# Two-layer attention and convolution backbone: the first attention stage in three key passes, with the second key group and the gates projected inside it

### Which function is being tuned?

```python
def _layer(x, mod, norm_g, w_in, q_g, k_g, conv_w, conv_b, pool_w, pool_scale, w_out, angs, ctx_k, ctx_v):
    shift, scl, gate = jnp.split(mod, 3, axis=-1)
    xn = _rmsnorm(x, norm_g) * (1 + scl) + shift
    proj = xn @ w_in
    q, k, v, z_a, h_c, b_c, c_c, z_c, u_p, z_p = jnp.split(proj, SPLIT_IDX, axis=-1)
    q = _rmsnorm(q.reshape(B, n, N_HEADS, HEAD_DIM), q_g)
    k = _rmsnorm(k.reshape(B, n, N_KV_HEADS, HEAD_DIM), k_g)
    ...
    q = _apply_rope(q, angs)
    k_all = jnp.concatenate([_apply_rope(k, angs), ctx_k], axis=1)
    v_all = jnp.concatenate([v, ctx_v], axis=1)
    attn = _attend(q, k_all, v_all) * jax.nn.silu(z_a)
    ...
    out = jnp.concatenate([attn, conv, pool], axis=-1) @ w_out
    return x + gate * out, k, v

# mod = silu(c) @ w_ada[l] + b_ada[l]; two layers (DEPTH = 2), then a last RMS norm;
# latents attend to 2048 latent keys and 256 cached ones (18 key tiles of 128), prompts to their own 256
```

### Which lines change?

The first attention runs in three passes: over the four key tiles of the own group for pairs 0, 1, 2; then the own and the second group for pair 3 and the second group for pairs 0, 1, 2; then the ten tiles left for all four. A middle pass adds to the partial sum in SBUF, and a fourth such buffer lies in the second half of `gbc`. `KV` and `KT` of K0[1] and the four `Z` move from the opening to the first attention's stage; the normed rows of K0[1] are still made in the opening. Statistics of K0[1] come after the own group's keys and values (`KX`), the gate's weights load with those of the queries, and the sync engine issues the rows of the third and fourth group only when the weights of the queries have landed. Units of the later stages are put in a slightly different order, without work added or taken away.

```diff
+KEY_TILES = {t: tuple(4 * t[2] + i for i in range(4)) for t in K0 + K1}
+READY = {S0[0]: {kt: t for t in K0 for kt in KEY_TILES[t]}, S1[0]: {kt: K1[2] for kt in FIRST_KEYS[S1[0]]}}
...
-SEGMENTS[S0[0]] = ([(S0[0], j, FIRST_KEYS[S0[0]]) for j in (0, 1, 2)] + [(S0[0], 3, FIRST_KEYS[S0[0]] + LAST_KEYS[S0[0]])]
-                   + [(S0[0], j, LAST_KEYS[S0[0]]) for j in (0, 1, 2)])
+OWN_KEYS, NEXT_KEYS = KEY_TILES[K0[0]], KEY_TILES[K0[1]]
+SEGMENTS[S0[0]] = ([(S0[0], j, OWN_KEYS) for j in (0, 1, 2)] + [(S0[0], 3, OWN_KEYS + NEXT_KEYS)] + [(S0[0], j, NEXT_KEYS) for j in (0, 1, 2)]
+                   + [(S0[0], j, LAST_KEYS[S0[0]]) for j in (3, 0, 1, 2)])
...
-    (None, [("MA", 0, 0, 0), ("WQ", 0), ("S", K0[0]), ("S", K0[1]), ("MA", 0, 0, 1), ("MA", 0, 1, 0), ("MA", 0, 1, 1), ("MA", 0, 2, 0),
-        ("MA", 0, 2, 1), ("MT", 0, 0), ("MT", 0, 1), ("Y", K0[0]), ("MA", 0, 3, 0), ("XE", K0[0]), ("MA", 0, 3, 1), ("N", K0[0], 0), ("MT", 0, 2),
-        ("MT", 0, 3), ("N", K0[0], 2), ("N", K0[0], 1), ("N", K0[0], 3), ("Y", K0[1]), ("KX", K0[0]), ("N", K0[1], 0), ("N", K0[1], 1),
-        ("KV", K0[0], 0), ("N", K0[1], 2), ("N", K0[1], 3), ("RM", K0[1]), ("RM", K0[0]), ("KV", K0[1], 0), ("WF", 0), ("KX", K0[1]), ("XE", K0[1]),
-        ("KV", K0[1], 1), ("KV", K0[0], 1), ("KC", K0[0]), ("KC", K0[1]), ("KT", K0[0]), ("Q", S0[0], 0), ("KT", K0[1]), ("Q", S0[0], 1),
-        ("RM", S0[0]), ("QC", S0[0], 0), ("QC", S0[0], 1), ("Z", S0[0], 0), ("Z", S0[0], 1), ("RL", K0[3]), ("Z", S0[0], 2), ("Q", S0[0], 2),
-        ("QT", S0[0], 0), ("Z", S0[0], 3), ("QT", S0[0], 1), ("Q", S0[0], 3), ("QC", S0[0], 2), ("QC", S0[0], 3), ("S", K0[2]), ("QT", S0[0], 2),
-        ("S", K0[3]), ("QT", S0[0], 3), ("RL", S0[1]), ("Y", K0[2])]),
...
+    (None, [("MA", 0, 0, 0), ("S", K0[0]), ("MA", 0, 0, 1), ("MA", 0, 1, 0), ("Y", K0[0]), ("MA", 0, 1, 1), ("WQ", 0), ("MA", 0, 2, 0), ("MT", 0, 0),
+        ("MT", 0, 1), ("MA", 0, 2, 1), ("MA", 0, 3, 0), ("N", K0[0], 0), ("MT", 0, 2), ("MA", 0, 3, 1), ("MT", 0, 3), ("N", K0[0], 1),
+        ("N", K0[0], 2), ("N", K0[0], 3), ("KX", K0[0]), ("S", K0[1]), ("RM", K0[0]), ("KV", K0[0], 0), ("KV", K0[0], 1), ("KC", K0[0]),
+        ("Q", S0[0], 0), ("RM", S0[0]), ("XE", K0[0]), ("Q", S0[0], 1), ("QC", S0[0], 0), ("KT", K0[0]), ("QC", S0[0], 1), ("Q", S0[0], 2),
+        ("QT", S0[0], 0), ("QC", S0[0], 2), ("Q", S0[0], 3), ("QT", S0[0], 1), ("Y", K0[1]), ("QC", S0[0], 3), ("QT", S0[0], 2), ("N", K0[1], 0),
+        ("N", K0[1], 1), ("N", K0[1], 2), ("N", K0[1], 3), ("RL", K0[3]), ("RM", K0[1]), ("WF", 0), ("QT", S0[0], 3)]),
+    (S0[0], [("KV", K0[1], 0), ("KV", K0[1], 1), ("Z", S0[0], 0), ("Z", S0[0], 1), ("XE", K0[1]), ("KC", K0[1]), ("Z", S0[0], 2), ("Z", S0[0], 3),
+        ("S", K0[2]), ("RL", S0[1]), ("RM", K0[3]), ("KT", K0[1]), ("by", 14), ("Y", K0[2]), ("S", K0[3]), ("N", K0[2], 0), ("N", K0[2], 1),
...
-        psums = T("psums", [128, 3, 2, 4], F32)
+        psums = T("psums", [128, 4, 2, 4], F32)
...
-                    if not ends_head(a, s):
+                    if begins_head(a, s) and not ends_head(a, s):
                         e.tensor_copy(out=psums[:, j, :, :], in_=o[:, :, :, 64])
                         e.tensor_copy(out=held, in_=o[:, :, :, 0:64]).then_inc(*up("dve_o", a, s))
                         return
+                    if not ends_head(a, s):
+                        e.tensor_tensor(out=psums[:, j, :, :], in0=o[:, :, :, 64], in1=psums[:, j, :, :], op=ALU.add)
+                        e.tensor_tensor(out=held, in0=o[:, :, :, 0:64], in1=held, op=ALU.add).then_inc(*up("dve_o", a, s))
+                        return
...
                     rope_load(S0[0])
+                    weights_in(0, ("Z", ZAO, HCO))
                     rope_load(K0[2])
                 elif kind == "WF":
-                    weights_in(0, ("Z", ZAO, HCO), ("F", HCO, IN_W))
+                    weights_in(0, ("F", HCO, IN_W))
...
-            for t in K0[1:4]:
+            group_in(K0[1][2])
+            wait(("d_wiQ", 0))
+            for t in K0[2:4]:
                 group_in(t[2])
```

More of the change, by code:

```diff
@@ L208, in ends_head, with begins_head @@
     t, j, kts = SEGMENTS[a][s]
-    return whole_segment(t, j, kts) or any(x[0:2] == (t, j) for x in SEGMENTS[a][:s])
+    return not any(x[0:2] == (t, j) for x in SEGMENTS[a][s + 1:])
+def begins_head(a, s):
+    t, j, kts = SEGMENTS[a][s]
+    return not any(x[0:2] == (t, j) for x in SEGMENTS[a][:s])
 def turned_at(a):
@@ L271 @@
[L271 to L295, removed]
@@ L305 @@
[L305 to L311, removed]
-        ("QC", S1[0], 1), ("KT", K1[2]), ("Z", S1[0], 1), ("idle", 8), ("QT", S1[0], 0), ("MA", 1, 4, 0), ("Q", S1[0], 2), ("idle", 8),
-        ("MA", 1, 4, 1), ("QC", S1[0], 2), ("MT", 1, 4), ("MA", 1, 5, 0), ("QT", S1[0], 1), ("QT", S1[0], 2), ("Q", S1[0], 3), ("MA", 1, 5, 1),
-        ("QC", S1[0], 3), ("MT", 1, 5), ("idle", 1), ("Z", S1[0], 2), ("QT", S1[0], 3), ("RL", K1[3])]),
@@ new lines @@
+    (S0[0], [("KV", K0[1], 0), ("KV", K0[1], 1), ("Z", S0[0], 0), ("Z", S0[0], 1), ("XE", K0[1]), ("KC", K0[1]), ("Z", S0[0], 2), ("Z", S0[0], 3),
+        ("S", K0[2]), ("RL", S0[1]), ("RM", K0[3]), ("KT", K0[1]), ("by", 14), ("Y", K0[2]), ("S", K0[3]), ("N", K0[2], 0), ("N", K0[2], 1),
+        ("N", K0[2], 2), ("N", K0[2], 3), ("Y", K0[3]), ("KV", K0[2], 0), ("XE", K0[2]), ("KV", K0[2], 1), ("N", K0[3], 0), ("idle", 4),
+        ("RM", K0[2]), ("N", K0[3], 1), ("N", K0[3], 2), ("N", K0[3], 3), ("KV", K0[3], 0), ("CK", 0), ("XE", K0[3]), ("XH", S0[0]), ("KC", K0[2]),
+        ("H", S0[0]), ("KT", K0[2]), ("KV", K0[3], 1), ("KC", K0[3]), ("f", S0[0], "zp1"), ("RM", S0[1]), ("f", S0[0], "zp0"), ("f", S0[0], "u1"),
+        ("KT", K0[3]), ("by", 30), ("f", S0[0], "u0"), ("f", S0[0], "h0"), ("f", S0[0], "c0"), ("f", S0[0], "h1"), ("f", S0[0], "c1"),
+        ("PO", S0[0], 1), ("XH", S0[1]), ("f", S0[0], "zc0"), ("f", S0[0], "b0"), ("PO", S0[0], 0), ("f", S0[0], "zc1"), ("idle", 4),
+        ("f", S0[0], "b1"), ("MA", 0, 4, 0), ("Y", S0[1]), ("H", S0[1]), ("idle", 11), ("N", S0[1], 0), ("N", S0[1], 1), ("MA", 0, 4, 1),
+        ("N", S0[1], 2), ("N", S0[1], 3), ("Q", S0[1], 0), ("Z", S0[1], 0), ("QC", S0[1], 0), ("Z", S0[1], 1), ("Q", S0[1], 1), ("Z", S0[1], 2),
+        ("QT", S0[1], 0), ("idle", 8), ("MT", 0, 4), ("QC", S0[1], 1), ("idle", 2), ("Q", S0[1], 2), ("QT", S0[1], 1), ("Z", S0[1], 3),
+        ("Q", S0[1], 3), ("QC", S0[1], 2), ("MA", 0, 5, 0), ("MA", 0, 5, 1), ("f", S0[1], "zp1"), ("f", S0[1], "zp0"), ("QC", S0[1], 3),
+        ("MT", 0, 5), ("QT", S0[1], 2), ("QT", S0[1], 3), ("S", P0), ("f", S0[1], "u1"), ("f", S0[1], "u0"), ("f", S0[1], "h0"), ("f", S0[1], "c0"),
+        ("f", S0[1], "h1"), ("f", S0[1], "c1"), ("PO", S0[1], 1), ("f", S0[1], "zc0"), ("f", S0[1], "b0"), ("PO", S0[1], 0)]),
@@ new lines @@
+    (S0[1], [("f", S0[1], "zc1"), ("f", S0[1], "b1"), ("Y", P0), ("AT", S0[0], 2), ("N", P0, 0), ("N", P0, 1), ("N", P0, 2), ("N", P0, 3),
+        ("Q", P0, 0), ("KV", P0, 0), ("KV", P0, 1), ("Z", P0, 0), ("KC", P0), ("O", S0[0], 0, 0), ("Z", P0, 1), ("QC", P0, 0), ("O", S0[0], 0, 1),
+        ("KT", P0), ("O", S0[0], 1, 0), ("Z", P0, 2), ("Q", P0, 1), ("QT", P0, 0), ("O", S0[0], 1, 1), ("Q", P0, 2), ("QC", P0, 1), ("Z", P0, 3),
+        ("f", P0, "zp1"), ("QT", P0, 1), ("O", S0[0], 2, 0), ("Q", P0, 3), ("f", P0, "zp0"), ("QC", P0, 2), ("O", S0[0], 2, 1), ("f", P0, "u1"),
+        ("O", S0[0], 3, 0), ("QT", P0, 2), ("O", S0[0], 3, 1), ("QC", P0, 3), ("f", P0, "u0"), ("QT", P0, 3), ("f", P0, "h0"), ("f", P0, "c0"),
+        ("f", P0, "h1"), ("f", P0, "c1"), ("PO", P0, 1), ("f", P0, "zc0"), ("f", P0, "b0"), ("PO", P0, 0), ("f", P0, "zc1"), ("f", P0, "b1"),
+        ("by", 41), ("Y", S0[2]), ("RL", S0[2]), ("XH", S0[2]), ("H", S0[2]), ("N", S0[2], 1), ("N", S0[2], 0), ("N", S0[2], 2), ("N", S0[2], 3),
+        ("RM", S0[2]), ("Q", S0[2], 0), ("Q", S0[2], 1), ("Z", S0[2], 0), ("QC", S0[2], 0), ("Z", S0[2], 1), ("QC", S0[2], 1), ("by", 50),
+        ("Z", S0[2], 2), ("O", P0, 0, 0), ("Q", S0[2], 2), ("QT", S0[2], 0), ("QC", S0[2], 2), ("XH", S0[3]), ("O", P0, 0, 1), ("O", P0, 1, 0),
+        ("QT", S0[2], 1), ("O", P0, 1, 1), ("Q", S0[2], 3), ("Z", S0[2], 3), ("QC", S0[2], 3), ("f", S0[2], "zp1"), ("f", S0[2], "zp0"),
+        ("O", P0, 2, 0), ("QT", S0[2], 2), ("O", P0, 2, 1), ("O", P0, 3, 0), ("f", S0[2], "u1"), ("O", P0, 3, 1), ("QT", S0[2], 3),
+        ("f", S0[2], "u0"), ("f", S0[2], "h0"), ("f", S0[2], "c0"), ("f", S0[2], "h1"), ("idle", 3), ("f", S0[2], "c1"), ("PO", S0[2], 1),
+        ("f", S0[2], "zc0"), ("f", S0[2], "b0"), ("PO", S0[2], 0), ("f", S0[2], "zc1")]),
@@ new lines @@
+    (S0[2], [("f", S0[2], "b1"), ("AT", S0[1], 3), ("idle", 8), ("O", S0[1], 0, 0), ("Y", S0[3]), ("O", S0[1], 0, 1), ("O", S0[1], 1, 0),
+        ("N", S0[3], 0), ("N", S0[3], 1), ("O", S0[1], 1, 1), ("N", S0[3], 2), ("N", S0[3], 3), ("Q", S0[3], 0), ("RL", S0[3]), ("Z", S0[3], 0),
```

(45 more changed lines are left out.)

51 lines of the change are left out of this document (12 added, 39 removed).

### What did one profiled run look like?

One profiled execution on the slowest core, in us unless ns is written; L12 is line 12 of the kernel. 1 busy time (PEld: TensorE's weight loads), 2 busy tenths in 40 slices (PEclk: granted clock), 3 DMA queues, 4 the chain that ended last, 5 costly groups with the idle time before them and its releaser, 6 DMA issues.

```text
span 1077.3 us, 20857 instructions; the slowest of 8 cores (1070.1 to 1077.4 us)
## 1 busy us (share of the span) xinstructions
PE 875.5 (81%) x7932; PEld 426.3 (40%) x7932; DVE 539.9 (50%) x964; ACT 631.5 (59%) x792; POOL 352.0 (33%) x407
## 2 busy tenths in 40 slices
...
DMA packets 41298, 74.53 MB, mean 69 GB/s; under 512 B 8880, under 2 KB 17328, under 8 KB 41200
## 3 DMA queue, kind: packets, MB, share of 16 engines
...
## 4 chain that ended last, share of the span: by engine, by line
PE 57%; ACT 13%; DVE 11%; issue 8%; DMA 5%; POOL 4%; SPq 1%; DVEq 0%; POOLq 0%; ACTq 0%
PE pp L794 12%; PE pp L946 10%; PE pp L982 9%; ACT pt L1173 7%; PE pp L860 6%; PE pp L744 4%; PE pp L765 4%; PE pp L703 3%; DMA wo<-w_ada 2%; PE pp L660 2%; ACT junk L1043 2%; PE pp L680 2%; DMA xb<-xs 2%; DVE R L1324 2%; DVE R L1229 1%
## 5 line engine op out<-in xcount | busy, mean ns | idle before, releaser
L1173 ACT ACTIVATE pt<-pp 128x1024 bf16<-128x1024 f32 x448 | 454.7, 1023 | 251.8 <-PE pp L946 233.7
L794 PE MATMUL pp<-xn,wi 128*128 128x512 bf16 x672 | 168.7, 385 | 2.2 <-DVE mixf L1353 1.1
L946 PE MATMUL pp<-qg,kv 64*128 64x512 bf16 x576 | 118.7, 409 | 45.9 <-ACT pt L1173 43.6
L982 PE MATMUL pp<-kv,pt 128*128 128x65 bf16 x2304 | 125.1, 199 | 6.2 <-ACT pt L1173 3.1
L982 PEld LDWEIGHTS pp<-kv,pt 128*128 128x128 bf16 x2304 | 89.9, 100 | 76.9 <-issue 73.3
L1707 POOL TENSOR_TENSOR xb<-R,xb 128x512 f32<-128x512 f32 x60 | 77.3, 1293 | 93.4 <-DVE R L1443 93.2
L946 PEld LDWEIGHTS pp<-qg,kv 64*128 64x128 bf16 x576 | 27.9, 93 | 153.3 <-ACT pt L1173 92.8
L1627 POOL TENSOR_SCALAR ss<-ss 128x8 f32<-128x8 f32 x42 | 10.2, 243 | 227.7 <-DVE ss L1269 227.5
L794 PEld LDWEIGHTS pp<-xn,wi 128*128 128x128 bf16 x672 | 58.9, 99 | 57.9 <-issue 3.0
L1634 POOL TENSOR_TENSOR rs<-ss,half 128x8 f32<-128x8 f32 x42 | 70.8, 1685 | 8.7 <-POOL ss L1627 8.4
L1700 POOL TENSOR_TENSOR mixf<-R 128x512 bf16<-128x512 f32 (+1 forms) x16 | 18.4, 1152 | 158.5 <-DVE R L1406 158.5
...
## 6 DMA issues: line engine op xcount, KB each, us to landing
...
```

Source lines behind the costliest of these rows:

```text
L794: mm = first(e.matmul(banks[b], lhsT=wi[:, k, FEATS[name]:FEATS[name] + 128], rhs=xn_of(t)[:, k, :], start=(k == 0), stop=(k == 7)))
L946: mm = e.matmul(banks[st + ab], lhsT=KT[64 * ab:64 * ab + 64, kt * 128:(kt + 1) * 128], rhs=q[64 * ab:64 * ab + 64, j, :], start=True, sto ...
L982: mm = e.matmul(banks[4 + ab][:, 66 * i:66 * i + 65], lhsT=pt[:, idx % NPT, ab * 512 + i * 128:ab * 512 + (i + 1) * 128], rhs=V[:, vt, ab, ...
L1173: e.activation(out=pt[:, idx % NPT, :], in_=pp[:, st * 512:(st + 2) * 512], func=AF.Exp, scale=0.125)._wait_ge(*at("st", a, idx)).then_inc ...
```

### How long did it take before?

| what | us |
|---|---|
| median of 3 runs | 1081.34 |
| lowest and highest | 1080.52, 1084.97 |
| the profiled execution, its own time | 1079.03 |
| its span, first to last instruction of the slowest core | 1077.4 |
| spans of the eight cores | 1070.1 to 1077.4 |
| TensorE (PE) busy | 875.5 (81%) |
| ScalarE (ACT) busy | 631.5 (59%) |
| VectorE (DVE) busy | 539.9 (50%) |
| GpSimd (POOL) busy | 352.0 (33%) |
| first exponential of the attention starts at | 123.5 |
| last exponential starts at | 1049.2 |

### What was expected?

The prediction took TensorE to bound the kernel from 150 us on, and a chain of latencies the opening. Its terms, -22 + 11 + 2 + 1 = -8 us from 1081.3, gave 1073 us, range 1063 to 1082.

### What happened to the run time?

Slower: a run takes 0.71% more time than it did.

The changed kernel is slower: 1093.3 us median of 13 runs against 1084.97 of the kernel before, the ratio 1.0071 with a 95% interval of 1.0048 to 1.0094, some 8 us. (A few runs of either kernel fell in a slower state of the chip and are left out of every ratio.) The profiled execution took 1090.7 us, the span of its slowest core 1089.1.

What follows compares the result with a forecast made beforehand.

Steps and rivals of the forecast that it cites:

- the forecast gain: Whole kernel: 8 us faster, 1073 us from 1081.3; chance of faster by over 0.5% 0.66.
- the short start: Opening: the first exponential was forecast at about 101 us in place of 123.5, 22 us earlier.
- TensorE bounds the kernel from 150 us on: After the opening: TensorE is busy 44.8 of 50 us there, ScalarE only 30.9.
- The moved work: First attention's stage: four gate tiles, 7.2 us of TensorE, and second group's keys and values, 3.8 us, in all 11.
- The first exponential 22 us earlier: Opening: second group's statistics, key scaling and rotation leave a chain of latencies with 22 us idle on TensorE; about 101 us.
- a price for 4 of its 22 us only: Opening: second group's statistics held the own group's normed rows on ScalarE, which ended at 66.7, some 4 us late.
- The added segment ends: First attention: four more ends, with VectorE's additions, cost 2 us; values matmuls had waited 6.2 us over 2304 instructions.
- 1 us for waits because VectorE and GpSimd start the stage loaded: First attention's stage: it starts with both engines already loaded, so 1 us is left for waits.
- the two terms for ends and waits: First attention: 2 us for added segment ends with VectorE's additions, 1 us for waits on loaded VectorE and GpSimd.
- Later stages carry the same work: Stages after the first attention: work is unchanged, so what the opening gains should reach the end.
- The strongest way to the other side: First attention: second group's keys come late, TensorE stands, its clock falls; about 1087 us; slower by over 0.5% chance 0.12.

### Why the kernel became slower and the prediction was wrong

The main cause: the first attention became 29 us longer (179.7 us in place of 151.1 from the first to the last of its 72 exponentials, medians of the cores), and the start that was to pay for it came only 12 us earlier. On core 2 the stage grew by 30.0 us: 14.0 are TensorE's busy time, nearly all of it the work moved in, and 16.0 are idle time of TensorE that wasn't there before, 36.4 us in place of 20.4. The largest single wait, 10.9 us, is for the normed rows of the third key group: their squares, rstd and rows were made in the opening, on engines that had time, and in the changed kernel stand one after another in front of TensorE inside the attention. A run shows that this is enough for the loss: with only those four squares, and the rstd behind them, put back into the opening, the ratio to the kernel before was 0.999 (0.9965 to 1.0014) in place of 1.0071 (1.0048 to 1.0094). It did not bring the forecast gain, so the short start (12 us in place of 22) and the dearer passes (5 us in place of 2) count too.

The prediction was 1073 us (1063 to 1082), 8 us faster. Point by point:

- TensorE bounds the kernel from 150 us on, so what is moved into that stage costs its own time: right in kind. The moved work, the second group's keys and values and four gate tiles, was forecast at 11 us and took 13.3 there, and TensorE's busy time in the stage rose by 14.0. But the stage was less bound by TensorE than before, with 36.4 us idle of 181.8.
- The first exponential 22 us earlier, at about 101: it came at 111.4, so 12 earlier. The sign held, the size was off by 10. On core 2 the first query matmul did start 17.1 us earlier (74.97 in place of 92.05), but from there to the first exponential 36.9 us passed in place of 31.5. Two parts of the opening were tested. The prediction took the second group's statistics to be out of the own group's way; they were, for the normed rows, but ScalarE then stood for them in front of the own keys (copies at 73.8 us, keys complete in PSUM at 68). With the squares moved behind the copies the first exponential came at 106.9; with the gates' weights fetched later as well, at 104.9. What remained was the chain of four query tiles over VectorE and GpSimd, 33 to 37 us from the first query matmul to the first exponential on core 2. The scaling and rotation of the second group's keys did leave that chain, as predicted. But VectorE still makes that group's normed rows (2.73 us) and its half of their scaling after the turn (1.89 us) inside it, and the prediction, which named a price for 4 of its 22 us only, has no term for them; what they cost was not tested.
- The added segment ends (a segment is one head pair's run of key tiles) and VectorE's additions at 2 us: they cost 5 us in the first attention. The three passes alone, in the kernel before, moved the end of the first attention by 5.5 us; TensorE waited 4.2 us for VectorE's additions there, 5.5 in the changed kernel. The prediction took the price from the waits of segments that end when VectorE is free. In the middle pass VectorE is at a rotation or a feature and comes to the additions after that, in its program's order, so the PSUM bank that the next values matmuls write to comes free late. In total that kernel was slower by 0.86% (0.60 to 1.11), some 9 us; 4 of them come up in the third and fourth attention and stay unexplained.
- 1 us for waits because VectorE and GpSimd start the stage loaded: this is the step that failed worst. The idle time grew by 16 us where the two terms for ends and waits had 3 together. The 10.9 us wait for the third group's rows is in neither. The diff showed it: the statistics of two groups and the rows of one go from the end of the opening's list into the attention's. The prediction counted what the change moves by TensorE's matmuls and left out what it moves by the other engines.
- Later stages carry the same work, so the gain reaches the end: wrong in the other direction. Their new order gave 8 us: with the old order of the later stages put back, the ratio was 1.0144 (1.0097 to 1.0191). Without that help the change would have cost twice as much, so the measured loss is small by luck.
- The strongest way to the other side, that the second group's keys come late, was not the one that happened: TensorE turned them without any wait. With the gates taken away from that place, and three features moved too, it waited 4.6 us for them and 8.6 for the fourth group's, and the ratio was 1.0197. The price named for that way, some 6 us slower, is near the 8 that were measured, but the mechanism was another.

The sum as forecast was -22 + 11 + 2 + 1 = -8 us. As it came out, by core 2's terms: -12 for the start, +14 TensorE's busy time, +16 idle time (10.9 for the third group's rows, 5.5 for VectorE's additions, 4.2 for rotated queries of the next block, a wait that no run looked into, and 4.7 less for exponentials), which is +18 on that core and +17 by the medians at the end of the first attention; then -10 later, 7 of them in the fifth attention. It leaves +7 in the profiles and +8 in the ratio. Against the forecast the start missed by 10, the moved work by 3 and the idle time by 13, and the later order hid 10 of these. The short start alone would have taken the whole forecast gain, and the idle time alone as well.
